# Odd projection with its fourth gated pair ahead of the latents' last blocks, 23 of its taps ahead of the prompt's attention, and a routing stage in which TensorE is given extra matmuls

## The chip, the core and the metric

The program runs on one NeuronCore of a Trainium2 chip. The metric is the device time of one execution in microseconds (us); the figure for the kernel before is the median of three runs.
## What is computed

One inference step of a two-layer decoder trunk over 1024 prompt tokens and 32 sample tokens (8 sequences of 4). The first layer is "even" (short convolutions and a gated recurrence), the second is "odd". Each layer ends with a mixture of experts. Cut from the reference, the parts that the change touches:

```python
def odd_mixer(x, buf_c, past_ckv, past_kpe, pos0, w_in, conv_c_w, conv_c_b, ...):
    z = x @ w_in
    glu_a, glu_b, q_a, kv_a, k_pe = jnp.split(z, ...)          # 512, 512, 384, 256, 32 columns
    u_c, new_buf_c = causal_dwconv(glu_a * jax.nn.sigmoid(glu_b), buf_c, conv_c_w, conv_c_b)   # 31 taps
    y_c = jax.nn.silu(layer_norm(u_c, ln_c_g, ln_c_b))
    q = (rms_norm(q_a, q_norm_g) @ w_q_b)                       # heads, q_pe gets the rotary
    ckv_new = rms_norm(kv_a, kv_norm_g)
    kpe_new = apply_rope(k_pe, pos)
    ...                                                         # latent attention: prompt, then samples
    return jnp.concatenate([y_c, y_d], axis=-1) @ w_out, ...

def moe(x, w_router, b_router, w_exp_in, w_exp_out):
    scores = jax.nn.sigmoid(xt @ w_router)                      # 16 experts in 4 groups
    ...                                                         # best group, then its top 2
    counts = jnp.bincount(flat_e, length=N_EXPERTS)             # tokens to places, sorted by expert
    ...
    yb = lax.map(expert_block, (xb, blk_e))                     # silu(x Wg) * (x Wu) @ Wout
```

## The kernel before

The kernel is written out by hand: each engine has its own program, its instructions run in that order, and semaphores join them. Nothing is scheduled by a tool. The stages follow one another on every engine: even layer, its output projection with normalisation (`pe_mix`, `dve_mix`), routing (`pe_route`, `dve_route`), experts, then the odd projection (`pe_odd`, `act_odd`, `pool_odd`, `dve_odd`), the prompt's attention (`pe_prompt` ...), the samples' attention, and again output projection, routing and experts.

**Routing**, once in each layer. The last token tile is normalised on VectorE, transposed on TensorE (L524), multiplied by the router (L550, L557), and VectorE selects experts (up to L762). TensorE counts tokens per expert (L827 to L829), VectorE works out each token's place (L766 to L790; L773 reads the counts from PSUM bank 0), TensorE turns the places into a table (L834, L837), VectorE writes the table (L804, which the profile shows as L271) and goes on to the gates (to L813), which TensorE places by L842. GpSimd reads three values of the plan into registers, copies a column of the table (L895) and issues an indirect DMA that gathers a granule of 32 tokens (L898). VectorE turns the granule (L1016), and TensorE's first expert matmuls (L952) start.

**Odd projection.** `BLOCKS` is the order in which TensorE takes the 14 blocks of output columns: three gated pairs (n = 0 to 5), five latent blocks (6 to 10; three for the queries, two for keys and values), the rotary key (11), and the fourth gated pair (12 and 14). One block is 3 x 8 matmuls of 352 columns (L1220); `squares` (L1228) sums squares of the latents, ScalarE takes roots, VectorE takes reciprocals (`rms`), `spread` (L1239) spreads them over partitions into PSUM banks 3 to 5, and VectorE scales the latents (`scale`, L1373). ScalarE drains each block; GpSimd multiplies each gated pair (L1311) and VectorE runs the 31-tap convolution of each pair's 128 channels (`conv_start` and `tap`; a tap is L271). The convolutions of pairs 0 to 2 run from end to end. Of pair 3's, the first 7 taps run in `dve_odd`, among the six rotary parts of the queries (L1258 on TensorE, L1367 to L1369 on VectorE), and the other 24 in the prompt's attention, six in each of its four units, behind the query tiles that `LATE` lists.

**Prompt attention.** Four units (two heads each). In a unit, TensorE's scores (L1420), VectorE's maximum (L1538 to L1540), ScalarE's exponent (L1494), VectorE's division (L1545, L1546), TensorE's transpose (L1427) and the product with V (L1437) go round 16 times.

Of the kernel before, what the change touches and what calls it, by code (L numbers as in the profile page):

```python
# [18 lines left out]
U32 = mybir.dt.uint32  # L19
# [3 lines left out]
P = 128  # L23
D = 1024
# [4 lines left out]
NT = 9  # L29
# [26 lines left out]
EARLY_TAPS, UNIT_TAPS = 7, 6  # L56
# [33 lines left out]
def build(nc, io):  # L90
    ctx = contextlib.ExitStack()
    with ctx:
# [444 lines left out]

        def pe_mix(pe, l):

            def turn(t):  # L540
                pe.wait_ge(sem("n_ln"), 18 * l + t + 1)
                pe.wait_ge(sem("n_tpo"), 1 + 18 * l + t)
                pe_transpose(xn[:, t % 3, :])
# [93 lines left out]
            route(NT - 2)  # L637
            turn(NT - 1)
# [73 lines left out]
        def dve_route(dve, D, l, part_of):  # L712
# [38 lines left out]
            if part_of == 0:  # L751
# [22 lines left out]
                 by_place.unsqueeze(1).broadcast_to([P, NT, GROUPS, PER_GROUP]), ALU.add))  # L774
            for k, oh in enumerate((oh1, oh2)):
                D(TT(tmp[:, :, :], pos[:, :, :], oh[:, :, :], ALU.mult))
                D(TR(destf[:, :].rearrange("p (t k) -> p t k", k=2)[:, :, k:k + 1], tmp[:, :, :], AX.X, ALU.add))
# [109 lines left out]
        def pool_experts(pool, l):  # L887

            u = f"e{l}_"
            pool.wait_ge(sem("m_kept"), l + 1)  # L890
# [6 lines left out]
            def gather(n):  # L897
                pool.indirect_dma_start(out=gx[n], out_offset=None, in_=x,  # L898
                                        in_offset=bass.IndirectOffsetOnAxis(ap=idx2[:, n:n + 1].bitcast(U32), axis=0)
                                        ).then_inc(sem(u + f"gx{n}"), 16)  # L900

            def ask(i, n):
                pool.wait_ge(sem(u + "xtb"), i * 2 + n + 1)
                fetch(i, n)
                pool.wait_ge(sem(u + "idx"), i * 2 + n + 1)
                part(pool)
                gather(n)

            def granule(i, n, slot):
                g = i * 2 + n  # L910
                pool.wait_ge(sem(u + "xtb"), g + 5)
                fetch(i + 2, n)
                pool.wait_ge(sem(u + "idx"), g * 2 + (4 + 1))
                part(pool)
                gather(n)
                give(i, n, slot)
# [90 lines left out]
        def dve_experts(dve, l):  # L1007
# [50 lines left out]
        GLU_AT = [(0, 1), (2, 3), (4, 5), (12, 14)]  # L1058
        BLOCKS = [(GLU_AT[g][p], (1 - p) * 512 + g * P, P) for g in range(3) for p in range(2)] \
            + [(6 + q, 1024 + q * P, P) for q in range(5)] + [(11, None, 2 * ROPE)] + [(GLU_AT[3][p], (1 - p) * 512 + 3 * P, P) for p in range(2)]  # L1060
# [153 lines left out]
        def pe_odd(pe):  # L1214
# [17 lines left out]
            def spread(n, kind):  # L1232
                pe.wait_ge(sem("o_inv"), 1)
                if kind == 0:
                    pe.wait_ge(sem("o_out"), 6 + 36)
                else:
                    pe.wait_ge(sem("o_scaled"), 1)
                for c in range(NC):
                    nc.tensor.matmul(PS[:, 3 * (n % 2) + c, 0:CW], ones[c * QS:(c + 1) * QS, :], rms[c * QS:(c + 1) * QS, kind, :],  # L1239
                                     start=True, stop=True).then_inc(sem("o_mm"), 1)  # L1240

            for m, (n, col, width) in enumerate(BLOCKS[2:], 2):
                if n == 12:
                    squares(6, (0, 1, 2), 3)
                    squares(7, (3, 4), 5)
                pe.wait_ge(sem(f"in_w_{m % 4}"), 64 + 16 * (m // 4 + 1))
                chunks(m % 4, 3 * n, width)
                if n in (12, 14):
                    spread(n + 1, (n - 12) // 2)
# [13 lines left out]
            pe.wait_ge(sem("o_scaled"), 1)  # L1263
            pe.wait_ge(sem("o_out"), 6 + 42)
            for n in range(6):
                rotary_part(n)

        def act_odd(act, A):
# [4 lines left out]
            def glu(g):  # L1273
                act.wait_ge(sem("o_prods"), 1 + g)
                for p, dst, fn in ((0, zs, ACT.Sigmoid), (1, za, ACT.Copy)):
                    n = GLU_AT[g][p]
                    for c in range(NC):
                        act.wait_ge(sem("o_mm"), mm_count(n, c))
                        AC(dst[:, c * CW:(c + 1) * CW], PS[:, 3 * (n % 2) + c, 0:CW], fn).then_inc(sem("o_out"), 1)

            for g in range(3):
                glu(g)
            for n in range(3):
                act.wait_ge(sem(f"n_out{n}"), 16 + 144)
            for q in range(6):
                n = 6 + q
                for c in range(NC):
                    cc = slice(c * CW, (c + 1) * CW)
                    act.wait_ge(sem("o_mm"), 10 + 3 * n + c + 1)
                    m, dst = (P, qT[:, q, cc]) if q < 3 else (P, ckvT[:, q - 3, cc]) if q < 5 else (2 * ROPE, kraw[:, cc])  # L1290
                    AC(dst, PS[0:m, 3 * (n % 2) + c, 0:CW], ACT.Copy).then_inc(sem("o_out"), 1)
                if q < 5:
                    act.wait_ge(sem("o_out"), 6 + 3 * n + 3)
                    AC(SQ_OF(q), qT[:, q, :] if q < 3 else ckvT[:, q - 3, 0:TOK], ACT.Square).then_inc(sem("o_sq"), 1)
            for n, size in enumerate((Q_RANK, KV_RANK)):
                act.wait_ge(sem("o_sum"), n + 1)
                AC(rms[:, n, :], PS[0:3 * QS, 6 + n, 0:CW], ACT.Sqrt, scale=1024.0 / size, bias=eps6[0:3 * QS, :]).then_inc(sem("o_root"), 1)
            glu(3)
# [4 lines left out]
        def pool_odd(pool, G):  # L1303
            CP, T2 = nc.gpsimd.tensor_copy, nc.gpsimd.tensor_tensor
            pool.wait_ge(sem("in_odd"), 96)
            for g in range(4):
                j = g % 2
                pool.wait_ge(sem("o_out"), 6 + (3 * (GLU_AT[g][1] + 1) if g < 3 else 42))
# [11 lines left out]
            pool.dma_start(io["odd_states"][:, :, 30:270], odp[:, :, OD_S:OD_N]).then_inc(sem("out_odd"), 16)  # L1320
            pool.wait_ge(sem("o_scaled"), 3)
# [4 lines left out]
        def dve_odd(dve, D):  # L1326
# [54 lines left out]
            dve.sem_inc(sem("o_scaled"), 1)  # L1381
            D(TT(kpeT[:, :], kraw[0:ROPE, :], cosq[0:ROPE, :], ALU.mult))
# [3 lines left out]
            D(nc.vector.tensor_copy(kpeS[:, :], kpeT[:, PROMPT:TOK]))  # L1386
            dve.wait_ge(sem("o_mm"), 10 + 3 * 15 + 3)
            D(scale(ckvT[:, 0, 0:TOK], 3))
            D(scale(ckvT[:, 1, 0:TOK], 4))
            dve.sem_inc(sem("o_scaled"), 1)  # L1390
            conv_start(3)
            for n in range(6):
                rotary_part(n)
                for k in ((1, 2), (3,), (4,), (5,), (6,), ())[n]:
                    D(tap(3, k))

        def sp_prompt(sp):
            sp.wait_ge(sem("o_mm"), 10 + 48)
# [9 lines left out]
        def pe_prompt(pe):  # L1408
            pe.wait_ge(sem("o_scaled"), 3)
            pe.wait_ge(sem("o_out"), 6 + 42)  # L1410
            pe.wait_ge(sem("out_odd"), 64)
# [70 lines left out]
        def act_prompt(act, A):  # L1482
            AC = nc.scalar.activation
            act.wait_ge(sem("out_odd"), 64)
# [42 lines left out]
        LATE = [3, 5, 8, 10, 12, 14]  # L1527

        def dve_prompt(dve, D):
            dve.wait_ge(sem("a_pe"), 6)  # L1530
            dve.wait_ge(sem("out_odd"), 64)
# [129 lines left out]
        def pe_sample(pe):  # L1661
# [16 lines left out]
            pe.wait_ge(sem("o_inv"), 2)  # L1678
# [526 lines left out]
```

## Time and profile before

| what | us |
|---|---|
| median of 3 runs | 2197.51 (2195.07 to 2198.41) |
| the profiled execution's own time | 2196.68 |
| its span, first to last instruction | 2194.8 |
| TensorE matmuls busy | 2008.5 (92%) |
| VectorE busy | 964.5 (44%) |
| ScalarE busy | 445.7 (20%) |
| GpSimd busy | 506.7 (23%) |
| mean granted TensorE clock | 0.957 |

A busy share is an average over stages that have different limits, so what a change is worth is read in its own stage: which wait ends last there. The granted clock has two levels, 1.00 (2.4 GHz) and 0.50 (1.2 GHz).

### The profile page before, as it was taken

To read this page: it belongs to the slowest core of one execution; us is meant where nothing else is said; L and a number is where in the kernel's file an instruction comes from. 1 tells how busy PE (TensorE), PEld (TensorE's weight loads), DVE (VectorE), ACT (ScalarE), POOL (GpSimd) and SP (SyncE) were. 2 spreads that over 40 slices of the span, in tenths; PEclk is the share of its full clock that TensorE was granted. 3 is DMA by queue.
4 is the path that set the end of the run, shared out by engine and by line. 5 is a ranking of instruction groups with operands and counts; after the bars stand their busy time and mean duration, and the time that the engine had idled before them with its cause. 6 is when DMAs were issued, how large, how long until landed. Compare 5 with 4: busy or idle time off the path is not lost. (4 is left out here: it accounts for less than half of the span.)

```text
span 2194.8 us, 52179 instructions
## 1 busy us (share of the span) xinstructions
PE 2008.5 (92%) x20968; PEld 1313.5 (60%) x20968; DVE 964.5 (44%) x1919; ACT 445.7 (20%) x918; POOL 506.7 (23%) x701
## 2 busy tenths in 40 slices
PE   9999999949999999699998997899899599999992
PEld 5666654437777776466555554666544377777771
DVE  2434243452222222589667778344534622222225
ACT  2322221110000000411125554333311200000003
POOL 0000000005555555011010000011000055555551
PEclk9999999969999999799999999899999699999996
DMA  5111206249988993711030001555062489888955
GB/s 163 49 39 30 96 15 236 106 180 329 351 274 295 325 339 48 267 48 34 10 130 7 7 0 50 209 216 200 16 249 98 185 306 363 284 279 259 338 133 187
DMA packets 147041, 370.56 MB, mean 169 GB/s; under 512 B 13168, under 2 KB 72704, under 8 KB 144880
## 3 DMA queue, kind: packets, MB, share of 16 engines
q1 hardware_dynamic: 111568, 284.48, 34.6%
q0 software_dynamic: 32080, 80.02, 14.1%
q10 hardware_dynamic: 3280, 4.45, 0.5%
q8 instruction: 83, 1.36, 0.2%
q14 instruction: 30, 0.25, 0.0%
HBM read 318.54 MB, written 50.38 MB: 168 GB/s over the span
## 5 line engine op out<-in xcount | busy, mean ns | idle before, releaser
L338 PE MATMUL PS<-xT,W 128*128 128x352 f32 x960 | 285.2, 459 | 1.0 <-DMA xT<-in_xT 0.5
L924 POOL DMA_INDIRECT acc<-yst,idxy x150 | 242.1, 1614 | 128.7 <-POOL idxy L921 117.2
L1016 DVE STREAM_TRANSPOSE yst<-yst 128x256 f32<-128x256 f32 x150 | 66.9, 446 | 410.5 <-PE PS L952 404.5
L338 PEld LDWEIGHTS PS<-xT,W 128*128 128x128 f32 x960 | 182.4, 190 | 103.1 <-issue 2.0
L534 PE MATMUL PS<-wo,yT 128*128 128x512 f32 x512 | 234.0, 605 | 0.8 <-ACT zG L349 0.8
L952 PE MATMUL PS<-xT,yst 128*32 128x256 f32 x3648 | 212.2, 384 | 4.3 <-DVE yst L1016 3.3
L963 PE MATMUL PS<-w,yst 128*32 128x256 f32 x3360 | 203.8, 379 | 1.9 <-DVE yst L1031 1.9
L997 ACT ACTIVATE yst<-PS 128x128 f32<-128x128 f32 x150 | 41.5, 277 | 734.5 <-PE PS L952 734.5
L898 POOL DMA_INDIRECT yst<-xm,idx x154 | 154.4, 1003 | 123.4 <-POOL idx L895 120.9
L952 PEld LDWEIGHTS PS<-xT,yst 128*32 128x32 f32 x3648 | 143.9, 111 | 60.5 <-issue 8.4
L952 PE MATMUL PS<-yT,yst 128*32 128x256 f32 x3072 | 175.9, 379 | 0.1
L1220 PE MATMUL PS<-xT,W 128*128 128x352 f32 (+1 forms) x576 | 171.2, 460 | 0.0
L952 PE MATMUL PS<-wo,yst 128*32 128x256 f32 x2880 | 164.9, 379 | 0.0
L963 PEld LDWEIGHTS PS<-w,yst 128*32 128x32 f32 x3360 | 132.1, 110 | 52.0 <-issue 3.2
L534 PEld LDWEIGHTS PS<-wo,yT 128*128 128x128 f32 x512 | 94.6, 192 | 105.4 <-issue 105.3
L952 PEld LDWEIGHTS PS<-yT,yst 128*32 128x32 f32 x3072 | 120.8, 110 | 45.3 <-issue 0.6
L1220 PEld LDWEIGHTS PS<-xT,W 128*128 128x128 f32 (+1 forms) x576 | 106.7, 186 | 64.2 <-issue 8.9
L952 PEld LDWEIGHTS PS<-wo,yst 128*32 128x32 f32 x2880 | 113.4, 110 | 42.0
L895 POOL COPY idx<-table 128x1 int32 (+1 forms) x154 | 30.9, 201 | 459.4 <-issue 375.9
L271 DVE SCALAR_TENSOR_TENSOR yT<-wo,odp,yT 128x1024 f32<-128x1024 f32 x96 | 127.3, 1326 | 3.3
L1026 DVE STREAM_TRANSPOSE yst<-yst 128x128 f32<-128x128 f32 x150 | 46.8, 312 | 168.0 <-PE PS L963 168.0
L963 PE MATMUL PS<-xrn,yst 128*32 128x256 f32 x1440 | 87.2, 379 | 0.0
(406 smaller groups left out, 2387.2 us busy)
## 6 DMA issues: line engine op xcount, KB each, us to landing
xT<-in_w_exp_in SPq DMA_DIRECT2D x24, 2048.0 KB, 15.8
w<-in_w_exp_out SPq DMA_DIRECT2D x22, 2048.0 KB, 16.9
yT<-in_w_exp_in SPq DMA_DIRECT2D x20, 2048.0 KB
wo<-in_w_exp_in SPq DMA_DIRECT2D x20, 2048.0 KB
xrn<-in_w_exp_out SPq DMA_DIRECT2D x10, 2048.0 KB, 16.3
W<-in_w_in_even SPq DMA_DIRECT2D x20, 512.0 KB, 4.0
xm<-xrn SPq DMA_DIRECT2D x18, 512.0 KB, 2.7
acc<-xrn SPq DMA_DIRECT2D x18, 512.0 KB, 4.0
```

What stands on the lines that cost most here:

```text
L271: return nc.vector.scalar_tensor_tensor(out, x, scalar, acc, ALU.mult, ALU.add)
L338: ins = nc.tensor.matmul(PS[:, n % 5, 0:CW], W5[:, p, k, :], xT[:, k, c * CW:(c + 1) * CW], start=(k == 0), stop=(k == KD - 1))
L534: ins = nc.tensor.matmul(PS[:, mix_bank(t) + n, :], yT[:, (k + 4 * l) % KD, rows(t)], wo[:, k, n * 512:(n + 1) * 512], start=(first and k ...
L895: nc.gpsimd.tensor_copy(idx2[:, n:n + 1], table[:, bass.ds(i * 2 + n, 1)]).then_inc(sem(u + "idx"), 1)
L898: pool.indirect_dma_start(out=gx[n], out_offset=None, in_=x, in_offset=bass.IndirectOffsetOnAxis(ap=idx2[:, n:n + 1].bitcast(U32), axis=0) ...
L924: pool.indirect_dma_start(out=y, out_offset=bass.IndirectOffsetOnAxis(ap=idxy[:, slot:slot + 1].bitcast(U32), axis=0), in_=ysb[slot], in_o ...
L952: ins = nc.tensor.matmul(PS[q * GR:(q + 1) * GR, 0, 0:2 * P], xtb[:, k, :], w1[s][:, k, q * 2 * P:(q + 1) * 2 * P], start=(k == 0), stop=( ...
L963: ins = nc.tensor.matmul(PS[q * GR:(q + 1) * GR, 1, 0:2 * P], ht[:, k, :], w2[s][:, k, q * 2 * P:(q + 1) * 2 * P], start=(k == 0), stop=(k ...
L997: nc.scalar.activation(sg[:, :], PS[:, 0, 0:P], ACT.Silu).then_inc(sem(u + "sg"), 1)
L1016: nc.vector.transpose(xtb[:, :, :].rearrange("p k t -> p (k t)"), gx[n]).then_inc(sem(u + "xtb"), 1)
L1026: nc.vector.transpose(ht[:, :, :].rearrange("p k t -> p (k t)"), hb[:, :]).then_inc(sem(u + "ht"), 1)
L1220: ins = nc.tensor.matmul(PS[0:m, (n0 + c) % 6, 0:CW], W4[:, slot, k, 0:m], xT[:, k, c * CW:(c + 1) * CW], start=(k == 0), stop=(k == KD - 1))
```

## The change

It does three things. First, the order of the odd projection: the fourth gated pair moves to n = 9 and 10, behind the three query blocks; the latents of keys and values follow (12, 13), and the rotary key is last (14). The query blocks' squares, root, reciprocal, spread and scaling are parted from those of keys and values. Second, of pair 3's convolution 23 taps are done in `dve_odd` (taps 0 to 18 at once, four among the rotary parts) and two in each unit of the prompt, behind query tiles 5 and 10. The prompt's engines wait for the state outputs alone, no longer for the latents' own stores. Third, in routing TensorE is given matmuls whose results nobody reads (`keep_busy`, 128 x 512 columns into bank 0): five behind the last projection matmul, five behind the router, four behind the counts once VectorE has read them (`r_pos`), two behind the table. And GpSimd's first two gathers take their indices straight from the table and stand ahead of the loads of the plan.

```diff
-EARLY_TAPS, UNIT_TAPS = 7, 6
+EARLY_TAPS, UNIT_TAPS = 23, 2
...
+        def keep_busy(n):
+            for _ in range(n):
+                nc.tensor.matmul(PS[:, 0, :], ones, cst[:, C_ONE:C_ONE + 512], start=True, stop=True)
...  pe_mix, at its end
             route(NT - 2)
+            pe.wait_ge(sem("m_ps"), 9 * l + 2 + NT - 1)
+            keep_busy(5)
             turn(NT - 1)
...  pe_route
+            keep_busy(5)
             pe.wait_ge(sem("r_chosen"), l + 1)
...
+            pe.wait_ge(sem("r_pos"), l + 1)
+            keep_busy(4)
             for q in range(2 * NT):
...
+            keep_busy(2)
             pe.wait_ge(sem("r_place"), 4 * l + 4)
...  pool_experts
+            def ask(g):
+                pool.wait_ge(sem(u + "xtb"), g + 1)
                 part(pool)
-                gather(n)
+                gather(g % 2, table[:, g:g + 1])
...
+            for g in range(2):
+                ask(g)
             pairs = pairs_of(pool)
             quads, rest = rounds_of(pool)
-            for g in range(4):
-                ask(g // 2, g % 2)
+            for g in range(2, 4):
+                ask(g)
...  the order of the blocks
-        GLU_AT = [(0, 1), (2, 3), (4, 5), (12, 14)]
+        GLU_AT = [(0, 1), (2, 3), (4, 5), (9, 10)]
+        LATENT_AT = [6, 7, 8, 12, 13]
...  pe_odd
             def spread(n, kind):
-                pe.wait_ge(sem("o_inv"), 1)
+                pe.wait_ge(sem("o_inv"), kind + 1)
...
-                if n == 12:
-                    squares(6, (0, 1, 2), 3)
-                    squares(7, (3, 4), 5)
+                if n == 13:
+                    pe.wait_ge(sem("o_scaled"), 1)
...
+                if n == 9:
+                    squares(6, (0, 1, 2), 3)
+                if n == 10:
+                    spread(11, 0)
...  dve_odd, behind the convolutions of pairs 0 to 2
-            dve.wait_ge(sem("o_root"), 2)
-            nc.vector.reciprocal(rms, rms).then_inc(sem("o_inv"), 1)
-            dve.wait_ge(sem("o_mm"), 10 + 3 * 13 + 3)
+            dve.wait_ge(sem("o_root"), 1)
+            nc.vector.reciprocal(rms[:, 0, :], rms[:, 0, :]).then_inc(sem("o_inv"), 1)
+            dve.wait_ge(sem("o_mm"), 10 + 3 * 11 + 3)
...
+            conv_start(3)
+            for k in range(1, EARLY_TAPS - 4):
+                D(tap(3, k))
+            dve.wait_ge(sem("o_out"), 6 + 42)
...  dve_prompt
-        LATE = [3, 5, 8, 10, 12, 14]
+        LATE = [5, 10]
```

Three places in the engines' programs show what moves. The rows are: line, operation, tiles and size, and the semaphores waited for.

TensorE in the odd projection, before: the squares of all latents (L1228), one block (n = 12), the spread for the queries (L1239), then the last block.

```order
L1228 MATMUL PS<-wo,cst 32x352 [waits o_sq]
L1228 MATMUL PS<-wo,cst 32x352 x8
...
L1220 MATMUL PS<-xT,W 128x352 [waits o_out,in_w_0]
L1220 MATMUL PS<-xT,W 128x352 x7
...
L1239 MATMUL PS<-yT,cst 128x352 [waits o_out,o_inv]
L1239 MATMUL PS<-yT,cst 128x352 x2
L1220 MATMUL PS<-xT,W 128x352 [waits o_out,in_w_1]
```

The same place in the changed kernel: the squares of the queries alone (L1243), the block n = 10, the spread (L1251), and behind it three blocks, of which the first is shown.

```order
L1243 MATMUL PS<-wo,cst 32x352 [waits o_sq]
L1243 MATMUL PS<-wo,cst 32x352 x8
L1235 MATMUL PS<-xT,W 128x352 [waits o_out,in_w_2]
...
L1251 MATMUL PS<-yT,cst 128x352 [waits o_out,o_inv]
L1251 MATMUL PS<-yT,cst 128x352 x2
L1235 MATMUL PS<-xT,W 128x352 [waits o_out,in_w_3]
L1235 MATMUL PS<-xT,W 128x352 x7
```

The spread, which waits for VectorE's reciprocal (`o_inv`), stood ahead of one block of 14 and stands ahead of three.

VectorE at that reciprocal (L1406) in the changed kernel: it stands, as L1376 did before, right behind the 30 taps of pair 2, and what follows it is the scaling of the queries and pair 3's convolution.

```order
L271 SCALAR_TENSOR_TENSOR yT<-wo,odp,yT 128x1024 [waits dve_step] x30
L1406 RECIPROCAL yT<-yT 96x352 [waits o_root]
L1403 SCALAR_TENSOR_TENSOR qT<-qT,gqk,PS 128x1056 [waits o_mm]
L1403 SCALAR_TENSOR_TENSOR qT<-qT,gqk,PS 128x1056 [waits dve_step] x2
L1375 TENSOR_TENSOR hw<-hs,odp 128x248 [waits dve_step,o_prod,o_prods]
```

What moved here is what stands behind the reciprocal; ahead of it nothing moved.

TensorE in routing, changed kernel: the router's last matmul (L562), then the added ones (L541) between the counts (L836 to L838) and the table (L845, L848).

```order
L562 MATMUL PS<-cst,yst 128x16 [waits m_lg,m_lp]
L541 MATMUL PS<-cst 128x512 x5
L836 MATMUL PS<-cum,cst 128x16 [waits r_chosen]
L837 MATMUL PS<-rt,cst 128x144
L838 MATMUL PS<-rt,cst 128x144
L541 MATMUL PS<-cst 128x512 [waits r_pos]
L541 MATMUL PS<-cst 128x512 x3
L845 MATMUL PS<-wo 32x104 [waits r_place]
...
L848 MATMUL PS<-wo,cst 128x104 [waits r_lanes]
L541 MATMUL PS<-cst 128x512 x2
L854 MATMUL PS<-wo 32x104 [waits n_tpo,r_place]
```

Each added group stands ahead of a wait of the next step, in TensorE's own order, so a group that runs late holds that step up.

## Rows read from the trace of the kernel before

**Rows 1.** Timeline of TensorE, first layer's routing: start, us, engine, line, passes, idle before.

```profile
312.04 25.99 PE L534 MATMUL PS<-wo,yT 128*128 128x512 f32 x60 [0.75 <-ACT zG L349]
350.14 8.83 PE L534 MATMUL PS<-wo,yT 128*128 128x512 f32 x20
433.44 1.04 PE L524 MATMUL PS<-cst,xrn 128*128 128x128 f32 x8
...
455.95 1.97 PE L524 MATMUL PS<-cst,xrn 128*128 128x128 f32 x8 [6.68 <-DVE xrn L706]
...
467.38 0.61 PE L827 MATMUL PS<-cum,cst 128*128 128x16 f32 x2 [6.09 <-DVE rt L762]
...
468.44 0.69 PE L829 MATMUL PS<-rt,cst 128*128 128x144 f32 x2
476.16 2.35 PE L834 MATMUL PS<-wo 128*32 128x104 f32 x36 [7.03 <-DVE wo L790]
...
482.94 1.95 PE L842 MATMUL PS<-wo 128*32 128x104 f32 x36 [3.32 <-DVE wo L813]
486.74 5.49 PE L952 MATMUL PS<-xT,yst 128*32 128x256 f32 x64 [1.86 <-DVE yst L1016]
...
493.13 3.66 PE L952 MATMUL PS<-xT,yst 128*32 128x256 f32 x64 [0.50 <-DVE yst L1021]
```

**Rows 2.** Timeline of VectorE and GpSimd in the same stage.

```profile
470.44 0.39 DVE L773 TENSOR_TENSOR rt<-PS,cnt 128x144 f32<-128x144 f32 x1
...
479.72 0.27 DVE L271 SCALAR_TENSOR_TENSOR table<-PS,cst 128x104 int32<-128x104 f32 x1 [0.20 <-PE PS L837]
...
483.17 1.04 POOL L898 DMA_INDIRECT yst<-xm,idx  x1 [0.90 <-POOL idx L895]
...
486.15 0.45 DVE L1016 STREAM_TRANSPOSE yst<-yst 128x256 f32<-128x256 f32 x1 [3.27 <-DMA yst<-xm,idx]
```

**Rows 3.** Windows of 1 us; the third number from the end is the granted clock.

```profile
340.00:341.00 1.00, 0.00 (x0) 0.00 (x0) 1.00 (x1) 0.00 (x0) 0.00 (x0) 0.66 1.02 410
...
452.00:453.00 1.00, 0.00 (x0) 0.00 (x0) 0.75 (x2) 0.07 (x1) 0.00 (x0) 0.98 1.06 430
...
490.00:491.00 1.00, 1.00 (x20) 0.54 (x16) 0.00 (x0) 0.00 (x0) 0.00 (x0) 0.75 0.17 62
```

**Rows 4.** Timeline of TensorE, odd projection up to the prompt.

```profile
937.23 142.31 PE L1220 MATMUL PS<-xT,W 128*128 128x352 f32 x480
1079.46 2.57 PE L1228 MATMUL PS<-wo,cst 128*32 128x352 f32 x24
...
1122.31 3.82 PE L1258 MATMUL PS<-qT,wqx 128*128 128x352 f32 x12 [2.00 <-DVE peT L1369]
1126.50 10.92 PE L1258 MATMUL PS<-qT,wqx 128*128 128x352 f32 x36 [0.37 <-DVE peT L1369]
```

**Rows 5.** Timeline of VectorE and GpSimd, odd projection.

```profile
945.64 41.56 DVE L271 SCALAR_TENSOR_TENSOR yT<-wo,odp,yT 128x1024 f32<-128x1024 f32 x30
...
1036.88 39.59 DVE L271 SCALAR_TENSOR_TENSOR yT<-wo,odp,yT 128x1024 f32<-128x1024 f32 x30
1083.26 4.55 DVE L1376 RECIPROCAL yT<-yT 96x704 f32<-96x704 f32 x1 [6.79 <-ACT yT L1297]
...
966.37 2.58 POOL L1311 TENSOR_TENSOR wo<-yT 128x1024 f32<-128x1024 f32 x1 [24.29 <-ACT yT L1279]
...
1112.79 2.38 POOL L1311 TENSOR_TENSOR wo<-yT 128x1024 f32<-128x1024 f32 x1 [110.11 <-ACT yT L1279]
```

**Rows 6.** Prompt: waits of its stretch, TensorE's timeline in unit 0, group of late taps.

```profile
PE PS L1427 <- DVE lngb L1546: 17.0, 30, 1.3
...
1159.04 0.55 PE L1427 MATMUL PS<-cst,lngb 128*128 128x128 f32 x3 [1.06 <-DVE lngb L1546]
...
1171.10 0.77 PE L1427 MATMUL PS<-cst,lngb 128*128 128x128 f32 x5 [0.66 <-DVE lngb L1546]
...
L271 DVE SCALAR_TENSOR_TENSOR yT<-wo,odk,yT 128x1024 f32<-128x1024 f32 x24 | 30.7, 1279 | 0.0
```

More of the change, by code:

```diff
@@ L914, in granule @@
                 part(pool)
-                gather(n)
+                gather(n, idx2[:, n:n + 1])
                 give(i, n, slot)
@@ L1232, in spread @@
             def spread(n, kind):
-                pe.wait_ge(sem("o_inv"), 1)
[L1234 to L1237, printed above, removed]
+                pe.wait_ge(sem("o_inv"), kind + 1)
+                pe.wait_ge(sem("o_out"), 6 + (30 if kind == 0 else 39))
                 for c in range(NC):
@@ L1263, in pe_odd @@
             pe.wait_ge(sem("o_scaled"), 1)
+            rotary_part(0)
             pe.wait_ge(sem("o_out"), 6 + 42)
-            for n in range(6):
+            squares(2, (3, 4), 5)
+            for n in range(1, 4):
+                rotary_part(n)
+            spread(15, 1)
+            for n in range(4, 6):
                 rotary_part(n)
@@ L1271, in act_odd, with gated, latent @@
             act.wait_ge(sem("o_zero"), 1)
[L1273 to L1286, printed above, removed]
+            def gated(g, p):
+                if p == 0:
+                    act.wait_ge(sem("o_prods"), 1 + g)
+                dst, fn = ((zs, ACT.Sigmoid), (za, ACT.Copy))[p]
+                n = GLU_AT[g][p]
+                for c in range(NC):
+                    act.wait_ge(sem("o_mm"), mm_count(n, c))
+                    AC(dst[:, c * CW:(c + 1) * CW], PS[:, 3 * (n % 2) + c, 0:CW], fn).then_inc(sem("o_out"), 1)
+            def latent(q, n, outs):
                 for c in range(NC):
                     cc = slice(c * CW, (c + 1) * CW)
-                    act.wait_ge(sem("o_mm"), 10 + 3 * n + c + 1)
+                    act.wait_ge(sem("o_mm"), mm_count(n, c))
                     m, dst = (P, qT[:, q, cc]) if q < 3 else (P, ckvT[:, q - 3, cc]) if q < 5 else (2 * ROPE, kraw[:, cc])
@@ L1292, in act_odd, with rooted @@
                 if q < 5:
-                    act.wait_ge(sem("o_out"), 6 + 3 * n + 3)
+                    act.wait_ge(sem("o_out"), 6 + outs)
                     AC(SQ_OF(q), qT[:, q, :] if q < 3 else ckvT[:, q - 3, 0:TOK], ACT.Square).then_inc(sem("o_sq"), 1)
-            for n, size in enumerate((Q_RANK, KV_RANK)):
+            def rooted(n, bank, size):
                 act.wait_ge(sem("o_sum"), n + 1)
-                AC(rms[:, n, :], PS[0:3 * QS, 6 + n, 0:CW], ACT.Sqrt, scale=1024.0 / size, bias=eps6[0:3 * QS, :]).then_inc(sem("o_root"), 1)
-            glu(3)
+                AC(rms[:, n, :], PS[0:3 * QS, bank, 0:CW], ACT.Sqrt, scale=1024.0 / size, bias=eps6[0:3 * QS, :]).then_inc(sem("o_root"), 1)
+            for g in range(3):
+                for p in range(2):
+                    gated(g, p)
+            for n in range(3):
+                act.wait_ge(sem(f"n_out{n}"), 16 + 144)
+            for q in range(3):
+                latent(q, LATENT_AT[q], 21 + 3 * q)
+            gated(3, 0)
+            rooted(0, 6, Q_RANK)
+            gated(3, 1)
+            for q in range(3, 5):
+                latent(q, LATENT_AT[q], 27 + 3 * q)
+            latent(5, 14, 42)
+            rooted(1, 2, KV_RANK)
             for g in range(3):
@@ L1307, in pool_odd @@
                 j = g % 2
-                pool.wait_ge(sem("o_out"), 6 + (3 * (GLU_AT[g][1] + 1) if g < 3 else 42))
+                pool.wait_ge(sem("o_out"), 6 + 3 * (GLU_AT[g][1] + 1))
                 if g > 1:
@@ L1381, in dve_odd @@
             dve.sem_inc(sem("o_scaled"), 1)
+            conv_start(3)
+            for k in range(1, EARLY_TAPS - 4):
+                D(tap(3, k))
+            dve.wait_ge(sem("o_out"), 6 + 42)
+            part(dve)
             D(TT(kpeT[:, :], kraw[0:ROPE, :], cosq[0:ROPE, :], ALU.mult))
@@ L1385, in dve_odd @@
             dve.sem_inc(sem("o_scaled"), 1)
[L1386 to L1391, printed above, removed]
             for n in range(6):
                 rotary_part(n)
-                for k in ((1, 2), (3,), (4,), (5,), (6,), ())[n]:
-                    D(tap(3, k))
+                if n == 1:
+                    dve.wait_ge(sem("o_root"), 2)
+                    nc.vector.reciprocal(rms[:, 1, :], rms[:, 1, :]).then_inc(sem("o_inv"), 1)
+                if n == 3:
+                    dve.wait_ge(sem("o_mm"), 10 + 3 * 15 + 3)
+                    D(scale(ckvT[:, 0, 0:TOK], 3))
+                    D(scale(ckvT[:, 1, 0:TOK], 4))
+                    dve.sem_inc(sem("o_scaled"), 1)
+                else:
+                    D(tap(3, EARLY_TAPS - (4, 3, 2, 0, 1)[n])) if n < 5 else D(nc.vector.tensor_copy(kpeS[:, :], kpeT[:, PROMPT:TOK]))
         def sp_prompt(sp):
-            sp.wait_ge(sem("o_mm"), 10 + 48)
+            sp.wait_ge(sem("o_mm"), 10 + 45)
             sp.wait_ge(sem("a_pe"), 1)
```

24 lines of the change are left out of this document (11 added, 13 removed).

## The prediction

> **What bounds the kernel now.** I read the page first: TensorE's matmuls are busy for 92% of the span, no other engine for half of it, so a gain has to be an idle stretch of TensorE, or matmuls of the lower clock, in a stage that the change touches. Then TensorE's timeline in each of the three.
>
> In routing of the first layer the reader is to see a chain with TensorE at short tasks: idle for 6.68 us ahead of the last transposes, 6.09 ahead of the counts, 7.03 ahead of the table, and the first expert matmuls at 486.74 [rows 1]. Between the table's write at 479.72 and these stand the GpSimd's gather and VectorE's turn of the granule [rows 2]. Windows of 1 us show the clock: full until 2.3 us after the work that ended at 338.0, until 3.7 us after the work that ended at 449.27 (455.95 less 6.68), and back at about 490.5, 3.8 us into the expert matmuls [rows 1, 3]. So the last transposes, the counts, the table and the first expert group run at 0.50: the transposes take 1.97 instead of 1.04, the first group 5.49 instead of 3.66.
>
> In the odd projection TensorE goes through ten blocks without a gap, 142.31/10 = 14.22 each, and before the prompt it waits only at the rotary parts, 2.00 and 0.37 [rows 4]. VectorE is the engine that is full there: its taps run from end to end and pair 2's end at 1036.88 + 39.59 = 1076.5 [rows 5]. In the prompt TensorE's waits for VectorE's division are 17.0 us in all, 30 waits of at most 1.3; the 24 late taps cost VectorE 30.7 [rows 6].
>
> **Odd projection.** The fourth pair's move costs TensorE no matmul. What moves is the spread for the queries: it stands ahead of three blocks now, and needs the reciprocal, which VectorE still takes only behind pair 2's taps. When does each arrive?
> - TensorE has nine blocks from 937.23 (four of the second and third pairs, three of the queries, two of the fourth pair; all have one width): 937.23 + 9 x 14.22 = 1065.2. The queries' squares are 18 of 24 matmuls, 1.9 of 2.57. It stands at the spread at 1067.1 [rows 4].
> - VectorE ended pair 2's taps at 1076.5 when GpSimd had nothing to do beside them. Now GpSimd's fourth product, which ran at 1112.79, comes at about 1067 and so beside these taps. Pair 0's taps, which had a product beside them, took 41.56, pair 2's 39.59: +2.0, so 1078.5. The reciprocal is of half the size, 4.55/2 = 2.3: 1080.8 [rows 5].
>
> TensorE idles for 13.7 us, and everything to the prompt's start hangs on the three blocks behind. In such a gap the clock falls, and takes 3.8 us of work to come back [rows 1, 3]: half of that is lost, +1.9. The rotary parts' waits of 2.37 go at most, since VectorE has the latents' scalings and four taps among them as before it had six: −2.4. **Sum +13.2.** Bounds: without GpSimd's slowing +11.2; with the old waits left +15.6. VectorE's 16 added taps ahead of the prompt cost nothing by this: behind the reciprocal TensorE has 3 x 14.22 = 42.7 us of blocks, VectorE three scalings and 18 taps of 1.28, some 27 to 28 with the scalings at a tap's price, and is idle for the rest. Without that cover all 16, 20.5 us, would delay the prompt. The shorter wait for stores (32 for 64) frees nothing that the rows show to be late.
>
> On GpSimd beside VectorE a rule speaks against the change. The row shows 2.0 us for one pair's product [rows 5]. By the Trainium skill (SBUF — State Buffer, "Who interferes with whom") a VectorE instruction that reads two operands from SBUF and a GpSimd instruction exclude each other from the shared port pair, and the loser waits. That would make it up to the product's own 2.4 to 2.6 instead of 2.0; the sum would rise by half a microsecond at most.
>
> **Prompt.** 16 of the 24 late taps go, 20.5 us of VectorE, but TensorE gains only where it waits behind them, so it can't be more than the waits' share: 17.0 x 16/24 = 11.3. In unit 0 the tap behind tile 3 is followed by a wait of 1.06 and the one behind tile 8 by 0.66 [rows 6]; both leave. Behind tiles 12 and 14 TensorE's score matmuls are long, and I find no wait there. Tile 3's I count whole, 1.28, since shorter waits follow the long one: four units of 1.28 + 0.66, **−7.8**. Bounds: −4 (the next instruction of VectorE is late in its turn, half of the 7.8 is left) and −11.
>
> **Routing, each layer.** The gather is asked for as soon as the table is written, without the copy, a wait of 0.90 for it and the loads of the plan ahead. Now it is issued at 483.17, 3.2 us after the table's write ended at 480.0; I let it come 2.9 earlier, and VectorE's turn with it. But then TensorE's own placing of the gates, which starts at 482.94 when VectorE has ended them, is last: it takes 1.95, or half of that at the full clock, and the experts start at 484.0 to 484.9 and not at 486.74 [rows 1, 2]. So 1.8 to 2.5; I take 2.4.
>
> The added matmuls take 25.99/60 = 0.433 a pass, 0.87 each at the full clock and 1.74 at the lower [rows 1]. At the full clock five end 4.3 us into a gap of 6.1 to 6.7, and four, from VectorE's reading of the counts at 470.8, end at 474.3, ahead of the table's start at 476.16: none is on the path. The gaps that are left are about 2 us each, as long as the 2.3 after which the clock fell once, and shorter than the 3.7 of the other [rows 1, 3]. Held throughout, the clock gives back half of the transposes (0.93), of the counts (0.65), of the table (1.17), and 1.83 of the first expert group: 4.6. Two places decide: 5 matmuls at half speed are 8.7 us and would hold the counts up by 8.7 − 6.09 = 2.6; four would hold the table up, 470.8 + 7.0 = 477.8, by 1.7. Since the clock fell once at 2.3 and matmuls that start at the lower clock come back late, I take two thirds of 4.6, 3.1. **Sum −5.5 a layer, −11.0 for two** (the second layer's stage has the same instructions of the same sizes). Bounds for one: 2.5 slower (2.6 and 1.7 lost, 1.8 gained) to 7.1 faster (2.5 and 4.6).
>
> How long TensorE may rest before it slows is the part that I know least. The rows show 2.3 and 3.7 us [rows 1, 3]. The Trainium skill (TensorE: Matmul & The Clock Gate, "Why this matters for your kernels") asks for no long idle gaps between bursts, and by it gaps as short as the ones left would cost nothing: the clock would hold, and the sum would be −14.0 for routing instead of −11.0. That is the second rival.
>
> **The sum.** 13.2 − 7.8 − 11.0 = −5.6 against the profiled execution's 2196.7: 2191.1. The median of the runs stands 0.8 above that execution, so 2191.9, faster by 0.25%. A measurement of this kernel can tell about 0.2%, 4.4 us, from no change.
>
> **The rivals.**
> - *The clock holds in part only*, because a gap of 2 us is enough to lose it: routing −3.0 a layer (2.4 and 0.6 of the clock), in all −0.6, 2196.9: no change. For it: the fall after 2.3 us. Against it: the one after 3.7.
> - *The clock never falls in routing*: −7.0 a layer, in all −8.6, 2188.9.
> - *The late taps were hidden*: VectorE's own chain of maximum and division, which stays, sets the waits, and the prompt gives 3 instead of 7.8: 2196.7, no change. For it: only some of the 30 waits stand behind a tap. Against it: waits of 1.06 and 0.66 right behind two that leave.
> - *No stall in the odd projection*, because TensorE is later at the spread or VectorE earlier at the reciprocal than I work out: +13.2 becomes −1 or so, and the time 2178. Against it: the blocks' 14.22 us is a mean of ten, and the taps' end is a row.
> - *The added matmuls are in the way* (slower). The clock has fallen when TensorE comes to the five ahead of the counts, they take 8.7 us, and the counts and the table wait for TensorE instead of VectorE: +2.5 a layer, +5.0 for two, with 13.2 − 7.8 in all +10.4: 2208. It decides once those five end later than VectorE's choice of experts. For it: a new group can begin at the lower clock. Against it: the router's work stands just ahead of it, and five stand ahead of the transposes.
>
> **How the numbers follow.** The forecast has 0.44; its own range from the bounds of routing and prompt is 2187 to 2196, and I put 0.36 of it on faster by over 0.2% and 0.08 on within. Clock held in part 0.20 (0.18 same, 0.02 slower), clock never falls 0.12 (faster), taps hidden 0.08 (same), no stall 0.06 (faster), in the way 0.10 (slower). Faster 0.36 + 0.12 + 0.06 = 0.54, same 0.08 + 0.18 + 0.08 = 0.34, slower 0.12. The range leaves out the last two rivals, 0.16, and little else: 2186 to 2200.
>
> **What the new profile would show.** Right: TensorE idle for 12 to 15 us ahead of the spread, released by VectorE's reciprocal, with a clock of 0.50 behind it; the prompt's first scores some 13 us later against the odd projection's start; VectorE idle ahead of the rotary key; TensorE's waits for the division down from 17.0 to about 9; the first expert matmuls some 5 us earlier against the router's work, and counts and table at their full-clock durations. Wrong: TensorE idle for less than 5 us ahead of the spread; the waits for the division still over 14; a transposes' or table row at 0.50; or counts that wait for nothing but TensorE itself.

## The result, and the profile after

The changed kernel takes 2204.19 us (median of 8 runs, 2200.39 to 2206.38) where the kernel before took 2197.20 beside it: a ratio of 1.0033, 95% interval 1.0022 to 1.0044, so 7 us slower. (Ratios and intervals are those on record; the medians' quotients differ from them by up to 0.0007.) The prediction said 5.6 faster, with a range up to 2200. Executions of one kernel differ in the clock that they are granted: of the eight of the changed kernel four had a mean of 0.960 or 0.961 and took 2205.4 to 2206.4, the profiled one among them, and four had 0.964 or 0.965 and took 2200.4 to 2203.0. The profiled executions differ by 8.4 us in their spans (2203.2 and 2194.8), and the starts of a few matmuls in both timelines divide them:

| stretch of TensorE's timeline | before | after | difference | predicted |
|---|---|---|---|---|
| start to last transposes of layer 0's routing (L524) | 455.95 | 455.45 | −0.5 | 0 |
| from there to the second group of expert matmuls | 37.18 | 32.97 | −4.2 | −5.5 |
| experts, to the odd projection's grouped blocks | 444.10 | 444.41 | +0.3 | 0 |
| odd projection, to the prompt's first matmul | 200.03 | 213.17 | **+13.1** | **+13.2** |
| the prompt's four units | 223.49 | 226.10 | **+2.6** | **−7.8** |
| samples' attention, output projection, to layer 1's last transposes | 362.62 | 364.41 | +1.8 | 0 |
| from there to the second group of expert matmuls | 36.44 | 33.10 | −3.3 | −5.5 |
| the rest | 434.99 | 433.59 | −1.4 | 0 |

Of the 14.0 us between −5.6 and +8.4 the prompt has 10.4 and routing 3.5. The odd projection did what was predicted. Timeline of TensorE in the changed kernel, to set beside [rows 4]:

```profile
932.83 113.76 PE L1235 MATMUL PS<-xT,W 128*128 128x352 f32 x384
1046.52 1.98 PE L1243 MATMUL PS<-wo,cst 128*32 128x352 f32 x18
1048.43 14.47 PE L1235 MATMUL PS<-xT,W 128*128 128x352 f32 x48
1076.36 1.55 PE L1251 MATMUL PS<-yT,cst 32*128 32x352 f32 x6 [13.47 <-DVE yT L1406]
1077.84 44.32 PE L1235 MATMUL PS<-xT,W 128*128 128x352 f32 x144
...
1127.15 10.92 PE L1271 MATMUL PS<-qT,wqx 128*128 128x352 f32 x36
...
1146.00 3.60 PE L1485 MATMUL PS<-ckvT,wuk 128*128 128x512 f32 x8
```

TensorE comes to the spread 130.1 us behind its first block and waits 13.47 for VectorE's reciprocal (L1406). The three blocks behind take 44.32, and the spread itself 1.55, where they take 42.87 and 0.87 without a fall of the clock (e4, below). The rotary parts show no wait any more. VectorE's timeline of the same kernel, to set beside [rows 5]:

```profile
1032.50 41.55 DVE L271 SCALAR_TENSOR_TENSOR yT<-wo,odp,yT 128x1024 f32<-128x1024 f32 x30
1073.97 2.34 DVE L1406 RECIPROCAL yT<-yT 96x352 f32<-96x352 f32 x1
...
1122.79 1.25 DVE L1417 TENSOR_TENSOR kpeT<-kraw,cosq 32x1056 f32<-32x1056 f32 x1 [12.57 <-ACT kraw L1305]
```

Pair 2's taps take 41.55 where they took 39.59, now that GpSimd's fourth product and the four short instructions behind it run beside them. GpSimd pays too: the product took 2.88 and the four 4.55 in all, for 2.38 and 1.24 before, where no taps ran beside them. Behind the early taps VectorE is idle for 12.57 us.

Routing in the first layer, TensorE's timeline, to set beside [rows 1]:

```profile
448.63 4.54 PE L541 MATMUL PS<-cst 128*128 128x512 f32 x10
455.45 1.61 PE L524 MATMUL PS<-cst,xrn 128*128 128x128 f32 x8 [2.29 <-DVE xrn L713]
...
460.27 7.44 PE L541 MATMUL PS<-cst 128*128 128x512 f32 x10
467.55 0.29 PE L836 MATMUL PS<-cum,cst 128*128 128x16 f32 x2
...
482.36 1.09 PE L854 MATMUL PS<-wo 128*32 128x104 f32 x36 [1.16 <-DVE wo L821]
483.87 3.66 PE L965 MATMUL PS<-xT,yst 128*32 128x256 f32 x64 [0.42 <-DVE yst L1029]
...
488.42 3.66 PE L965 MATMUL PS<-xT,yst 128*32 128x256 f32 x64 [0.49 <-DVE yst L1034]
```

The experts start earlier, and here at the full clock (3.66 where the first group took 5.49; in the second layer it took 5.12 for 5.17). But the clock fell at 455.9 all the same, so the five matmuls ahead of the counts took 7.44 us, and the counts have no wait in front: they came 12.10 us behind the transposes, 0.7 later than before.

In the prompt TensorE's waits for the division went down from 17.0 us to 12.1 (waits of the prompt's stretch: us, times, longest):

```profile
PE PS L1464 <- DVE lngb L1583: 12.1, 22, 1.3
```

and yet the stage became longer. What grew is the time at the lower clock. Windows of 20 us from the first copy of V in each of the four units (in which the small query tiles lie); the third number from the end is the granted clock. First the kernel before:

```profile
1148.00:1168.00 20.00, 15.64 (x86) 8.89 (x85) 18.34 (x55) 10.63 (x31) 0.00 (x0) 1.00 0.05 15
1203.54:1223.54 20.00, 17.89 (x85) 9.99 (x84) 17.95 (x55) 10.17 (x29) 0.00 (x0) 0.83 0.04 12
1259.55:1279.55 20.00, 16.45 (x85) 9.26 (x84) 17.89 (x54) 10.11 (x29) 0.00 (x0) 0.91 0.04 12
1315.61:1335.61 20.00, 16.29 (x85) 9.57 (x84) 17.88 (x55) 10.07 (x29) 0.00 (x0) 0.91 0.00 0
```

Then the changed kernel:

```profile
1156.74:1176.74 20.00, 17.80 (x74) 9.99 (x72) 15.75 (x50) 9.06 (x27) 0.00 (x0) 0.74 0.35 141
1213.77:1233.77 20.00, 17.59 (x85) 10.24 (x84) 16.58 (x53) 9.92 (x29) 0.00 (x0) 0.83 0.04 11
1269.92:1289.92 20.00, 17.98 (x76) 10.19 (x76) 15.96 (x50) 9.18 (x28) 0.00 (x0) 0.74 0.04 10
1326.72:1346.72 20.00, 17.40 (x85) 10.12 (x84) 16.50 (x53) 9.78 (x29) 0.00 (x0) 0.83 0.00 0
```

A mean of 0.83 over 20 us is 20 x 0.17 / 0.5 = 6.8 us at 0.50. Added up from windows of 1 us, before has 0, 6.8, 3.4 and 3.4 us at the lower clock, 13.7 in all; after has 10.2, 6.8, 10.2 and 6.8, 34.1 in all. The first fall in unit 0 is the telling one. TensorE's timeline there, of before:

```profile
1151.46 0.63 PE L1420 MATMUL PS<-K,Q 96*128 96x256 f32 x2
1153.36 0.33 PE L1427 MATMUL PS<-cst,lngb 128*128 128x128 f32 x1 [1.26 <-DVE lngb L1546]
1153.56 0.91 PE L1420 MATMUL PS<-K,Q 96*128 96x384 f32 x2
```

and of the changed kernel, 8.75 us later:

```profile
1160.21 0.63 PE L1457 MATMUL PS<-K,Q 96*128 96x256 f32 x2
1162.11 0.33 PE L1464 MATMUL PS<-cst,lngb 128*128 128x128 f32 x1 [1.26 <-DVE lngb L1583]
1162.31 1.55 PE L1457 MATMUL PS<-K,Q 96*128 96x384 f32 x2
```

Up to there the rows of the prompt agree to a hundredth, waits included; then the same scores take 0.91 in one kernel and 1.55 in the other. No late tap has run by then in either (the first stood behind tile 3). So two theories: **A**, the small tiles of each unit leave TensorE thin (short matmuls between short waits), and whether the clock falls there depends on where they lie in time, not on the taps; **B**, it is the missing taps that make it fall.

### The profile page after: what moved, and what is told of

Read it like the earlier page. It is cut to its first block and busy times, and to the rows that moved or that the text cites. A ratio compares the mean times of both kernels' runs of the same rounds, so it can differ in the third digit from the quotient of the medians.

```text
span 2203.2 us, 52267 instructions
## 1 busy us (share of the span) xinstructions
PE 2044.9 (93%) x21032; PEld 1326.0 (60%) x21032; DVE 968.4 (44%) x1920; ACT 444.3 (20%) x917; POOL 508.3 (23%) x693
## 5 line engine op out<-in xcount | busy, mean ns | idle before, releaser
L1029 DVE STREAM_TRANSPOSE yst<-yst 128x256 f32<-128x256 f32 x150 | 66.9, 446 | 403.9 <-PE PS L965 402.1
L911 POOL DMA_INDIRECT yst<-xm,idx x146 | 146.5, 1003 | 116.6 <-POOL idx L908 115.3
L271 DVE SCALAR_TENSOR_TENSOR yT<-wo,odp,yT 128x1024 f32<-128x1024 f32 x112 | 149.7, 1337 | 3.9
L911 POOL DMA_INDIRECT yst<-xm,table x8 | 8.2, 1031 | 384.8 <-DVE table L271 372.1
```

Source lines behind the costliest of these rows:

```text
L271: return nc.vector.scalar_tensor_tensor(out, x, scalar, acc, ALU.mult, ALU.add)
L911: pool.indirect_dma_start(out=gx[n], out_offset=None, in_=x, in_offset=bass.IndirectOffsetOnAxis(ap=idx.bitcast(U32), axis=0)).then_inc(se ...
L1029: nc.vector.transpose(xtb[:, :, :].rearrange("p k t -> p (k t)"), gx[n]).then_inc(sem(u + "xtb"), 1)
```

## The experiments

**Routing alone** (e1). The kernel before with the routing part of the change, nothing else.

> The kernel before with the routing part alone (added matmuls and early gathers). From the two traces routing gained 4.2 us in the first layer and about 4.7 in the second, so 8.9 us faster than before: 2188.3; the prediction's own term said 11.0 (2186). Odd projection and prompt have the instructions of before. Theory A (the prompt's lower clock comes and goes with the moment at which its thin first tiles fall, not with the taps): the time that the prompt spends at the lower clock can differ from before's 13.6 us by several us although nothing in it is changed, and the total by half of that. Theory B (taking the late taps away is what makes the clock fall): the prompt shows about 13.6 us at the lower clock, as before.

It took 2187.92 us against 2196.69, ratio 0.9953 (0.9940 to 0.9966): 8.8 faster. That it is the 8.9 of the expectation is luck: in the profiled executions routing gained 12.4 in the two layers, and the prompt, with before's very instructions, lost 2.8. It took 226.3 us, with 6.8, 10.2, 6.8 and 10.2 us at the lower clock, 34.1 in all. Windows from the first V copy of each unit:

```profile
1140.14:1160.14 20.00, 17.51 (x85) 9.98 (x84) 17.85 (x54) 10.04 (x29) 0.00 (x0) 0.83 0.05 14
1196.27:1216.27 20.00, 17.88 (x74) 10.11 (x74) 17.04 (x51) 9.07 (x28) 0.00 (x0) 0.74 0.05 14
1253.36:1273.36 20.00, 17.69 (x85) 10.01 (x84) 17.85 (x54) 10.05 (x29) 0.00 (x0) 0.83 0.04 13
1309.48:1329.48 20.00, 17.90 (x74) 10.12 (x74) 17.04 (x51) 9.07 (x28) 0.00 (x0) 0.74 0.00 0
```

With all 24 late taps in place the clock fell as much as in the changed kernel. That is against B. And with all taps in place the waits for the division were no longer than in the changed kernel:

```profile
PE PS L1440 <- DVE lngb L1559: 12.3, 23, 1.3
```

So the fall of the waits from 17.0 to 12.1 in the changed kernel can't be put down to the taps; it goes with the time at the lower clock. (In e8 below, with 17.1 us of it and all taps, they were 15.9.)

In routing the clock held here up to the counts, behind the same wait of 2.29 us ahead of the transposes:

```profile
455.21 1.09 PE L524 MATMUL PS<-cst,xrn 128*128 128x128 f32 x8 [2.29 <-DVE xrn L713]
...
458.87 4.54 PE L541 MATMUL PS<-cst 128*128 128x512 f32 x10
465.12 0.40 PE L836 MATMUL PS<-cum,cst 128*128 128x16 f32 x2 [1.71 <-DVE rt L769]
```

It fell only from 468.5 to 471.9, and the four added matmuls there took 5.40 instead of 3.70. Transposes to second expert group took 30.72 us in the first layer and 30.50 in the second: 6.5 and 5.9 less than before, where the changed kernel had 4.2 and 3.3.

**Taps out** (e2). The kernel before, blocks and routing as they were, but 16 of the 24 late taps are left out and nothing is done in their place.

```diff
-EARLY_TAPS, UNIT_TAPS = 7, 6
+EARLY_TAPS, UNIT_TAPS = 7, 2
...
-        LATE = [3, 5, 8, 10, 12, 14]
+        LATE = [5, 10]
```

> The kernel before with 16 of the fourth pair's 31 taps left out (those behind query tiles 3, 8, 12 and 14 of each unit); nothing is done in their place, and the blocks' order and routing are those of before. The prediction's prompt term: 7.8 us faster, 2189.4. Theory B: the clock falls in every unit, some 34 us of the prompt at the lower clock instead of 13.6, and the time is 2 to 4 us above before. Theory A: waits of TensorE for the division fall by about 5 us (17.0 to 12), the lower clock may take any length from 0 to 35 us, and the time follows it by half a microsecond for each.

2194.78 against 2196.69, ratio 0.9987 (0.9978 to 0.9995): 1.9 faster. The prompt took 221.5 us with 0, 0, 10.2 and 6.8 us at the lower clock, 17.1 in all. Two units in which the clock held without the taps speak against B once more; and the gain is far from 7.8. The waits for the division went to 14.4 us.

**Added matmuls in the prompt** (e3), in the changed kernel.

```diff
                             scores(2 * t + 2 + j, u0)
+                            if t < 3:
+                                nc.tensor.matmul(PS[:, 1, 0:256], ones, cst[:, C_ONE:C_ONE + 256], start=True, stop=True)
                             turn(2 * t + j, u0)
```

> The changed kernel with one matmul of 128x256, whose result nobody reads, between the scores and the transpose of each of the first six query tiles of each unit of the prompt (24 in all, 0.44 us each at the full clock). If the lower clock is what the prompt lost (both theories), and this is enough to hold it: 34.2 us at the lower clock go to under 7, worth 13 us, less some 3 to 5 us of the added matmuls that don't fit into waits: 2204 to about 2195. If the lower clock is not what costs, or the added matmuls are too short to hold it: 2204 to 2208.

2196.36 us, 7.8 less than the changed kernel and no different from before (ratio 0.9995, 0.9986 to 1.0004). The clock never fell in the prompt; of its four windows the first:

```profile
1156.87:1176.87 20.00, 18.35 (x104) 12.04 (x103) 16.97 (x54) 10.66 (x31) 0.00 (x0) 1.00 0.34 137
```

The prompt took 217.7 us instead of 226.1: 34.1 us of lower clock had cost 8.4, a quarter of a microsecond each. I had expected 13 less 3 to 5. Half is what TensorE alone loses; but while it is slow it waits less for VectorE, as the waits above show (17.0, 15.9 and 12.3 us with 13.7, 17.1 and 34.1 at the lower clock and all taps in place). The added matmuls themselves cost nothing that shows: a unit in which the clock held took 54.29 us with them and without (unit 0 of e3 and of e2).

**Late spread** (e4), in the changed kernel: blocks of keys and values at n = 11 and 12, the spread behind them, VectorE's first 9 taps ahead of the scaling.

```diff
-        LATENT_AT = [6, 7, 8, 12, 13]
+        LATENT_AT = [6, 7, 8, 11, 12]
...
-                if n == 10:
-                    spread(11, 0)
+                if n == 12:
+                    spread(13, 0)
...
+            conv_start(3)
+            for k in range(1, 10):
+                D(tap(3, k))
-            dve.wait_ge(sem("o_mm"), 10 + 3 * 11 + 3)
+            dve.wait_ge(sem("o_mm"), 10 + 3 * 13 + 3)
...
-            conv_start(3)
-            for k in range(1, EARLY_TAPS - 4):
+            for k in range(10, EARLY_TAPS - 4):
```

> The changed kernel with the spread for the queries moved behind both blocks of keys and values, and VectorE's first 9 taps of the fourth pair moved ahead of the queries' scaling, so that TensorE has 28.6 us of blocks between the fourth pair and the spread. If the stall of 13.5 us at the spread is what the odd projection lost: TensorE doesn't stop there, the prompt starts some 14 us earlier against the odd projection's start (about 99 us behind the first block instead of 113), and the time is 2190, if the prompt's lower clock stays as long. Rival: VectorE, which is full from pair 0's taps to the rotary parts, is late there instead, and only 3 to 6 us come back: 2199.

2186.61 against 2196.69, ratio 0.9953 (0.9941 to 0.9965), 17.6 less than the changed kernel. (The two distances in that text lack a hundred: 199 and 213 were meant.) TensorE's timeline has no wait left:

```profile
1047.31 42.87 PE L1235 MATMUL PS<-xT,W 128*128 128x352 f32 x144
1090.11 0.87 PE L1251 MATMUL PS<-yT,cst 32*128 32x352 f32 x6
1090.91 14.41 PE L1235 MATMUL PS<-xT,W 128*64 128x352 f32 x48
...
1129.16 3.60 PE L1485 MATMUL PS<-ckvT,wuk 128*128 128x512 f32 x8
```

From the first block (931.71) to the prompt it is 197.5 us: 15.7 less than in the changed kernel, 2.6 less than before, with 16 more taps done on the way. The prompt lost the clock for 27.3 us instead of 34.1, and took 2.2 less.

**Both repairs** (e5): e3 and e4 together.

> The changed kernel with both repairs: the spread for the queries behind the blocks of keys and values, and the 24 added matmuls in the prompt. With the late spread alone the prompt took 223.9 us with 27.3 of them at the lower clock; with the added matmuls alone 217.7 with none. If the two are independent: 2186.6 less 6.2, 2180.4, and no low clock in the prompt. If the clock falls again in the prompt because it starts at another moment: about 2185.

2180.05 against 2198.05, ratio 0.9921 (0.9908 to 0.9934). The prompt took 217.5 us, none at the lower clock, and the time is the 2180.4 expected of two independent repairs.

**Added matmuls in the kernel before** (e6): the edit of e3 there, all late taps kept.

> The kernel before with the 24 added matmuls in the prompt and all 24 late taps kept. With the clock held in both, this prompt against that of the changed kernel with added matmuls (217.7 us) gives what 16 late taps are worth: by unit 0, where the clock held with and without them (66.3 and 65.2), 1.1 a unit, so 222.2 in all and 2195.5 for the kernel; by the prediction's term of 7.8, 225.5, slower than before's 223.5 by 2; if the 13.7 us of lower clock cost a quarter each and the taps nothing more, 220.1 and 2193.4.

2196.52 against 2198.05, ratio 0.9992 (0.9984 to 1.0001). The prompt took 221.8 us, none at the lower clock. Against e3's 217.7, with the clock held in both, the 16 taps are worth **4.1 us**, 0.9 to 1.1 a unit. Unit 0, in which the clock held in the kernel before too, took 55.43 us with the added matmuls and without.

**Gathers alone** (e7): the kernel before with the early gathers, no added matmuls.

> The kernel before with the early gathers of routing alone, without added matmuls. The prediction's term: 1.8 to 2.5 a layer, so 3.6 to 5 us faster, 2192.3, with transposes, counts, table and the first expert group at the lower clock as before. What the added matmuls gave is then the rest of the 8.8 us of the routing part. If the gathers were worth nothing without the added matmuls (the placing of the gates ends last at the lower clock): 2196.

2192.61 against 2198.05, ratio 0.9975 (0.9966 to 0.9983): 5.4 faster. From the counts to the second expert group it is 23.36 us in the first layer and 22.50 in the second, where before had 25.75 and 25.00: 2.4 and 2.5.

**A shift** (e8): the kernel before with two matmuls ahead of the prompt.

```diff
             pe.sem_inc(sem("a_yt"), 2)
+            for n in range(2):
+                nc.tensor.matmul(PS[:, 3, :], ones, cst[:, C_ONE:C_ONE + 512], start=True, stop=True)
```

> The kernel before with two matmuls of 128x512 ahead of the prompt's first, whose results nobody reads, so that the whole prompt comes 1.7 us later and nothing else in it differs. If the lower clock depends on when the first tiles of a unit fall in time (theory A): units 0 to 3 show another pattern than 0, 6.8, 3.4 and 3.4 us, in steps of 3.4. If the instructions of the prompt decide: the same pattern, 13.7 in all.

One run, 2198.25 us. Windows from the first V copy of each unit:

```profile
1148.74:1168.74 20.00, 17.34 (x85) 9.97 (x84) 17.61 (x54) 9.70 (x29) 0.00 (x0) 0.83 0.05 15
1205.11:1225.11 20.00, 15.75 (x87) 8.99 (x86) 18.44 (x55) 10.67 (x31) 0.00 (x0) 1.00 0.04 13
1260.53:1280.53 20.00, 17.77 (x85) 9.99 (x84) 17.85 (x54) 10.07 (x29) 0.00 (x0) 0.83 0.04 13
1316.64:1336.64 20.00, 16.54 (x85) 9.27 (x84) 18.00 (x55) 10.22 (x29) 0.00 (x0) 0.91 0.00 0
```

Unit 0, which had held the clock, loses it, and unit 1, which had lost it, holds it: 6.8, 0, 6.8 and 3.4 us, with nothing in the units changed. So the instructions of a unit don't decide whether it holds the clock, as A has it. That the shift decides is not shown, since executions of the same instructions differ as well. The changed kernel, e1, e3, e4, e5 and e9 (below) have the same instructions up to the end of the first layer's routing. Its last transposes, which start within 1.5 us of one another, took 1.09 in e1 and e5, 1.13 in e4, 1.57 in e3, 1.61 in the changed kernel, and in e9 all of it ran at the lower clock:

```profile
455.26 1.97 PE L524 MATMUL PS<-cst,xrn 128*128 128x128 f32 x8 [2.28 <-DVE xrn L713]
```

**Ahead of the samples too** (e9): e5 with eight matmuls of 128x512 where TensorE waits for the samples' first weights.

> The changed kernel with both repairs and eight matmuls of 128x512, whose results nobody reads, between the prompt's last sums of squares and the samples' first matmuls, where TensorE waits 7 us for a load of weights and the clock falls (the 32 matmuls behind the wait took 7.04 us at the lower clock). If the clock is what that stretch loses: the 32 matmuls take 3.5, the 12 behind them half of 2.7, and what is left of some 20 us at the lower clock gives 1 us more; 2180.1 less 5 to 6, 2174.5. If TensorE isn't what the samples' start hangs on (ScalarE, VectorE and loads): 2178 to 2180.

2177.53 against 2196.14, ratio 0.9906 (0.9892 to 0.9919). The 32 matmuls behind the wait took 3.93 us instead of 7.04, but at 1363 the clock fell after all, with the next ones at 2.72 as before. Beside e5's ratio (0.9921) the intervals overlap, so the times don't show what this adds. The profiled spans are equal (2175.4 and 2175.5), but in parts they are not: from the prompt's end to layer 1's last transposes e9 took 360.9 us where e5 took 365.4 and no other run less than 362.5, while its routing in the two layers, with the same instructions, took 66.9 where e5's took 61.2: it ran 23.9 us at the lower clock there, e5 6.8.

## Why the prediction was wrong

**Odd projection: right, in its parts too.** A stall of 13.47 for 13.7; taps slowed by 41.55 − 39.59 = 1.96 for 2.0; 44.32 − 42.87 and 1.55 − 0.87, in all 2.1, at the lower clock for 1.9; the old waits of 2.4 gone; +13.1 for +13.2. On GpSimd beside VectorE the Trainium skill (SBUF — State Buffer, "Who interferes with whom") would have allowed the whole product's 2.4 to 2.6; the taps measured 1.96, the row's value. (That value is the price of five GpSimd instructions beside the taps, in pair 0 as in pair 2, and not of the product alone, as the prediction has it.) e4 shows the cause: without the stall all of it came back, and 2.6 more. So the rival without a stall was refuted for the change as it was written.

**Routing: mechanism right, one term that is not one number.** The gathers' 2.4 a layer was measured at 2.4 and 2.5 (e7). The clock's term, 3.1 a layer, is what is left: 4.2 − 2.4 = 1.8 and 3.3 − 2.5 = 0.8. In the changed kernel the clock fell behind a wait of 2.29 us ahead of the transposes in layer 0, and the five matmuls ahead of the counts were then late, which was the rival "in the way" at a price of 0.7 instead of 2.6. But the same routing instructions took 30.7 to 33.9 us in the first layer of six kernels and 30.5 to 33.1 in the second, so that the clock's term was 0.9 to 4.1 and 0.8 to 3.4 (most in e1 and e5, where the clock fell for 3.4 us a layer), for a ceiling put at 4.6. The 3.1 lies inside; that the profiled execution of the changed kernel had 1.8 and 0.8, near the 0.6 of the rival "the clock holds in part only", is that execution's luck. Three slips of the working change little: 142.31/10 is 14.23, not 14.22; experts at 484.0 would be 2.7 early, not 2.5; and the counts' 0.65 leaves out one of their three rows (L828, 0.83), with which the counts take 1.75 from 467.38 to 469.13 and the ceiling is about 4.8. On gaps the Trainium skill (TensorE: Matmul & The Clock Gate, "Why this matters for your kernels") asks that there be no long ones between bursts of matmuls. With the same gap of 2.29 us in both, the transposes kept the clock in e1 and lost it in the changed kernel, so no rule on the length of the gap alone fits the two.

**Prompt: the step that failed.** "16 of the 24 late taps go ... **−7.8**" became +2.6. Two things were wrong in it. The first is the size: waits of 1.06 and 0.66 behind two taps were counted as if nothing else ended there. With the clock held the 16 taps were worth 4.1 (e6 against e3), the low end of the bounds; that is the rival "the late taps were hidden", nearly. The second was not in the sum at all: I read the granted clock in routing and never in the prompt, where before already lost it for 13.7 us. And the two don't add up. Prompts with the same time at the lower clock, with and without the 16 taps:

| us at the lower clock | 24 late taps | 8 late taps | the 16 taps are worth |
|---|---|---|---|
| 0 | 221.78 (e6) | 217.68 (e3) | 4.1 |
| 17.1 | 223.77 (e8) | 221.54 (e2) | 2.2 |
| 34.1 | 226.34 (e1) | 226.09 (changed kernel) | 0.2 |

The longer TensorE ran at the lower clock here, the less it waited for VectorE, and the less it saved to take work from VectorE. From before's 223.50 the longer time at the lower clock made +2.8, as in e1 with before's prompt, and the taps gave 0.2 back at that clock: +2.6, the row of the table. Against the prompts with the clock held, the lower clock cost 1.7 us before, 4.6 in e1 and 8.4 in the changed kernel. Why it was lost for 34.1 us and not 13.7 is not explained by the taps: the same small tiles lost it for 13.7, 34.1, 13.7 and 17.1 us in four kernels with 24 late taps (before, e1, e7, e8), and for 34.1, 27.3 and 17.1 in three with 8 (changed kernel, e4, e2).

**Elsewhere.** The samples' start waited 8.30 us for its weights where it had waited 7.09; with the other +0.6 and −1.6 of the table I did not follow it further. What sets where the clock falls, so that one and the same stretch of work holds or loses it, stays open. One execution of each kernel was profiled, and the first layer's routing shows that executions of the same instructions differ; so it is not shown either that the change made the prompt lose the clock for longer.

## What to carry to other kernels

The small tiles, with single waits of at most 1.3 us, lost the clock in two to four of their four units in each of the seven kernels without added matmuls: look at the granted clock of every stage that the change moves, not only of those that it edits. A small matmul in each wait cost nothing here and made the stage's time the same from kernel to kernel (217.7, 217.5 and 217.5 us in e3, e5 and e9). It has to fit into the wait: in routing the larger groups held the counts up when the clock fell. Before work is taken off an engine, ask whether the engine that waits for it will still wait when it is slow. When a consumer is moved ahead of other work, work out both arrivals at its wait: the stall of 13.5 us could be read from four rows, and two blocks of work put ahead of the consumer covered it (e4).

## What was not expected of the hardware

The lower clock came and went in units of identical instructions, after rows that agreed to a hundredth of a microsecond. And a microsecond at the lower clock cost less than the 0.5 that TensorE alone would lose: 0.12 to 0.13 with all late taps in place (before, e8, e1) and 0.23 to 0.25 with 16 of them gone (e2, e4, changed kernel).
